# Four rearrangements in a three-stage transformer block: first norms, a block sum, key loads, and squares

**Profile.** How to read it: one execution, slowest core, us unless ns; L and a number is a source line. 1 busy time by engine, 2 the same in 40 slices (tenths; PEclk the granted TensorE clock), 3 DMA queues, 4 the chain that set the end, 5 groups by cost and what they waited for, 6 DMA issues and landing times.

```text
span 2696.9 us, 50935 instructions; the slowest of 8 cores (2680.1 to 2696.9 us)
## 1 busy us (share of the span) xinstructions
PE 2569.0 (95%) x16520; PEld 1269.1 (47%) x16520; DVE 1552.5 (58%) x2427; ACT 1343.3 (50%) x1742; POOL 1141.7 (42%) x1017
## 2 busy tenths in 40 slices
PE   4889999999999999999899999989899999999998
PEld 2334444444444444445465555554344444444443
DVE  6564674675574478786332222436656765765762
ACT  3350451352252245555799999975423532542531
POOL 5671582483372245343111000217725733752740
PEclk9999999999999999998999999999999999999999
DMA  5963453454446543437432222327734534544422
GB/s 169 215 219 125 175 207 134 164 196 157 149 174 155 142 129 123 134 98 177 111 96 72 83 85 86 113 89 227 238 129 161 191 144 154 192 152 155 177 99 102
DMA packets 114226, 397.47 MB, mean 147 GB/s; under 512 B 12848, under 2 KB 48304, under 8 KB 90928
## 3 DMA queue, kind: packets, MB, share of 16 engines
q1 hardware_dynamic: 106064, 377.35, 41.4%
q0 software_dynamic: 7904, 16.86, 3.9%
HBM read 343.00 MB, written 68.03 MB: 152 GB/s over the span
## 4 chain that ended last, share of the span: by engine, by line
PE 69%; ACT 8%; DMA 6%; POOL 5%; issue 5%; DVE 4%; SPq 2%; DVEq 0%; ACTq 0%; POOLq 0%
PE A_X L33 11%; PE C_X L33 11%; ACT D_PT L1446 8%; PE A_Y L317 7%; PE C_Y L317 7%; PE A_X L317 5%; PE A_Z L317 5%; PE C_Z L317 5%; PE D_pS L33 5%; PE C_X L317 4%; PE B_pP L33 3%; DMA A_stg<-f1w 3%; DMA C_stg<-f2w 2%; PE D_pY L33 2%; PE D_pO L33 2%
## 5 line engine op out<-in xcount | busy, mean ns | idle before, releaser
L1446 ACT ACTIVATE D_PT<-D_pS 128x1536 bf16<-128x1536 f32 (+2 forms) x384 | 492.3, 1350 | 56.0 <-PE D_pS L33 53.8
L33 PE MATMUL A_X<-A_W2h,A_aT 128*128 128x512 bf16 x1408 | 309.9, 379 | 0.1
L251 POOL TENSOR_TENSOR A_ring<-A_stg 128x1024 bf16<-128x1024 f32 x88 | 208.1, 2364 | 218.7 <-DMA A_stg<-f1w 144.6
L317 PE MATMUL C_Y<-C_S,C_ring 128*128 128x512 bf16 x1056 | 260.6, 381 | 16.9 <-DVE C_X L534 16.8
L317 PE MATMUL A_Y<-A_S,A_ring 128*128 128x512 bf16 x1056 | 260.5, 381 | 16.7 <-DVE A_X L534 16.6
L1319 POOL TENSOR_TENSOR D_rr<-D_ss,G_mhalf 128x4 f32<-128x4 f32 x64 | 65.3, 1021 | 465.2 <-DVE D_ss L1469 465.2
L251 POOL TENSOR_TENSOR C_ring<-C_stg 128x1024 bf16<-128x1024 f32 x88 | 208.1, 2365 | 107.4 <-PE C_Y L317 56.4
L33 PEld LDWEIGHTS D_pO<-D_V,D_PT 128*128 128x128 bf16 x4224 | 178.1, 98 | 85.8 <-issue 14.3
L33 PEld LDWEIGHTS A_X<-A_W2h,A_aT 128*128 128x128 bf16 x1408 | 136.4, 98 | 159.6 <-issue 1.2
L33 PE MATMUL D_pO<-D_V,D_PT 128*128 128x65 bf16 x4224 | 192.7, 194 | 3.8 <-issue 1.5
L33 PE MATMUL D_pS<-D_qc,D_Kb 70*128 70x512 bf16 (+3 forms) x672 | 178.7, 355 | 17.8 <-ACT D_PT L1446 17.4
(11 more groups left out here) (169 smaller groups left out, 4500.6 us busy)
## 6 DMA issues: line engine op xcount, KB each, us to landing
A_stg<-f1w SPq DMA_DIRECT2D x88, 1024.0 KB, 5.3
C_stg<-f2w SPq DMA_DIRECT2D x88, 1024.0 KB, 5.4
A_xres<-x SPq DMA_DIRECT2D x32, 512.0 KB, 4.1
x1s<-A_xres SPq DMA_DIRECT2D x32, 512.0 KB, 3.0
B_xin<-x1s SPq DMA_DIRECT2D x32, 512.0 KB, 6.9
D_xres<-x1s SPq DMA_DIRECT2D x32, 512.0 KB, 3.3
x2s<-D_xres SPq DMA_DIRECT2D x32, 512.0 KB, 3.0
C_xin<-x2s SPq DMA_DIRECT2D x32, 512.0 KB, 5.1
```

Of the source, the lines that this page charges most:

```text
L33: return e.matmul(out, lhsT=lhsT, rhs=rhs, start=first, stop=last)
L251: e.tensor_tensor(out=rg[:, 3:5, :, :], in0=st[:, 1, :, :].rearrange("p (m k) f -> p m k f", m=2), in1=st[:, :, 0:4, :], op=ALU.subtract). ...
L317: ins = e.matmul(out[n % 2][:, :], lhsT=rg[:, block, k, :], rhs=moving[:, k, :], start=first and k == 0, stop=k == 3, skip_group_check=True)
L1446: e.activation(out=self.PT[n % 3][:, 0:width], in_=self.pS[n % 2][:, 0:width], func=AF.Exp).then_inc(self.s_P, 1)
```

**Starting point.**

| what | value |
|---|---|
| median of 3 runs | 2696.67 us |
| lowest run | 2695.4 us |
| profiled execution | 2698.4 us |
| its span, slowest core | 2696.9 us (cores: 2680.1 to 2696.9) |
| TensorE matmul busy | 2569.0 us (95%) |
| VectorE, ScalarE, GpSimd busy | 1552.5, 1343.3, 1141.7 us |
| one exponential of 128x1536 on ScalarE (L1446) | 1350 ns, x384 |
| one square of 128x1024 on ScalarE (L416) with its read of the sum | 1.06 + 0.19 us |
| one GpSimd weight difference of 128x1024 (L251) | 2364 ns, x88 |
| one final scaling on VectorE, three SBUF operands, 128x1024 (L494) | 1306 ns, x32 |
| one last product of a unit, 128x512 (L512) | 680 ns, x88 |
| granted clock, share of full | 44 to 190 us: 0.95; 1262 to 1300 us: 0.81; 1900 to 1940 us: 0.91; 190 to 700 us: 1.00 |

**Task.**

```python
x = x + 0.5 * swiglu(rmsnorm(x, ffn1_norm_g), ffn1_w1, ffn1_w3, ffn1_w2)   # silu(h @ w1) * (h @ w3)) @ w2
x = x + hybrid_mixer(rmsnorm(x, mix_norm_g), ...)                          # gating heads and attention heads
x = x + 0.5 * swiglu(rmsnorm(x, ffn2_norm_g), ffn2_w1, ffn2_w3, ffn2_w2)
return rmsnorm(x, final_norm_g)
...
def forgetting_attention(q, k, v, f_logit, b_f):        # 8 heads of 64, causal, query blocks of 128
    F = cumsum(log_sigmoid(f_logit + b_f))
    logits = q k^T / sqrt(64) + F[t] - F[s]
    return softmax(logits) @ v
```

**Modification.** In stage A's opening, six row tiles are loaded before the first weights (four before), GpSimd norms all eight before it prepares weights, and ScalarE makes every second scaled bf16 row tile. In the units of A and C the fourth block sum (c22) goes to SBUF, into a double-buffered `r7`, in place of PSUM; it no longer waits for the silu of the first sum, and the first product of the unit after next waits for that silu in place of `m2`. The twelve loads of second weights are issued in units 1 to 17, two in every three, in place of units 2 to 13. In attention the keys and values of chunks 3 to 7 are loaded one chunk ahead, each after the queries of the chunk before, in place of all at the start. In the last attention chunk VectorE makes the eight squares of stage C's first rows in place of ScalarE.

```diff
+        self.r7 = [at("r7%d" % i, [128, 512], F32, o) for i, o in enumerate((tmp + 6144, (203776, 69760)[p]))]
...
-                if b == 0 and 2 <= f < 14:
-                    self.pool_w2(e, f - 2)
+                if b == 0 and 1 <= f < 19 and f % 3:
+                    self.pool_w2(e, 2 * (f // 3) + f % 3 - 1)
...
         if n >= 2:
-            e.wait_ge(F.m2, n - 1)
+            e.wait_ge(F.sil1, n - 1)
...
+    def act_hbf(self, e, rl):
+        r = self.g0 + rl
+        e.wait_ge(self.F.rstd, r + 1)
+        e.wait_ge(self.F.hbf, r)
+        if r >= 2:
+            e.wait_ge(self.F.tp, r - 1)
+        e.activation(out=self.hbf[r % 2][:, :], in_=self.xbuf(rl)[0][:, :], func=AF.Copy,
+                     scale=self.rstd[:, rl:rl + 1]).then_inc(self.F.hbf, 1)
+
+    def dve_sq(self, e, rl):
+        buf, sem, count = self.xbuf(rl)
+        e.wait_ge(sem, count)
+        e.wait_ge(self.F.sq, self.g0 + rl)
+        e.scalar_tensor_tensor(out=self.junk[:, :], in0=buf[:, :], scalar=1.0, in1=buf[:, :], op0=ALU.mult, op1=ALU.mult,
+                               accum_out=self.ssq[:, rl:rl + 1]).then_inc(self.F.sq, 1)
...
-        e.tensor_tensor(out=self.aTt[:, f, 512:1024], in0=self.sil[1][n % 2][:, :], in1=self.X[n % 2][:, :], op=ALU.mult).then_inc(self.F.m2, 1)
+        e.tensor_tensor(out=self.aTt[:, f, 512:1024], in0=self.sil[1][n % 2][:, :], in1=self.r7[n % 2][:, :], op=ALU.mult).then_inc(self.F.m2, 1)
...
-        e.tensor_tensor(out=self.r7[:, :], in0=v1[:, :], in1=Z[:, :], op=ALU.add).then_inc(F.r7, 1)
+        e.tensor_tensor(out=self.r7[n % 2][:, :], in0=v1[:, :], in1=Z[:, :], op=ALU.add).then_inc(F.r7, 1)
...
-        e.wait_ge(F.sil1, n + 1)
-        e.tensor_tensor(out=X[:, :], in0=self.r7[:, :], in1=Y[:, :], op=ALU.add).then_inc(F.c22, 1)
+        e.tensor_tensor(out=self.r7[n % 2][:, :], in0=self.r7[n % 2][:, :], in1=Y[:, :], op=ALU.add).then_inc(F.c22, 1)
...
-        for c in range(4, NCH):
-            self.sp_k(e, c)
-            self.sp_v(e, c)
         for n in range(self.N):
             for c in range(2, NCH):
                 if n == self.start_of(c - 1) + 1:
                     self.sp_q(e, c)
+                    if c < NCH - 1:
+                        self.sp_k(e, c + 1)
+                        self.sp_v(e, c + 1)
...
-            if n in self.sq_at:
-                after.act_norm(e, self.sq_at[n])
...
+            if n in self.sq_at:
+                after.dve_sq(e, self.sq_at[n])
...
-        for rl in range(4):
+        for rl in range(6):
             A.sp_load_x(e, rl)
         A.sp_load_w(e, 0)
...
-        for rl in range(4):
+        for rl in range(8):
             A.pool_norm(e, rl)
         A.pool_prep(e, 0)
-        for rl in range(4, 8):
-            A.pool_norm(e, rl)
...
-        for rl in range(4):
+        for rl in range(8):
             A.act_norm(e, rl)
+            if rl % 2 == 0 and rl > 0:
+                A.act_hbf(e, rl - 1)
         A.act_prep(e, 0)
...
-            if r < 7:
+            if r % 2 and r < 7:
                 A.dve_norm(e, r + 1)
             A.dve_evac(e, r)
```

**Forecast.** TensorE, busy 2569 of 2696.9 us, was taken as the bound, so only its idle stretches and their low clock could be saved; savings at four places were summed to 37 us, giving 2660 us, range 2636 to 2688 us.

**After the run.** Run time went down by 0.97%.

The changed kernel takes 2675.39 us by the median of five runs, 2670.85 us in the lowest, against 2696.67 us before. The ratio to the kernel before is 0.9903, with an interval of 0.9881 to 0.9925, which on 2696.67 us is 26 us less (20 to 32). The ratio leaves out runs in which one die ran at a lower clock; the median does not, so the two differ a little.

What follows compares the result with a forecast made beforehand.

Steps and rivals of the forecast that it cites:

- the opening: Start of stage A: norming all eight rows before the first weight preparation shortens TensorE's first wait, counted as 8 us.
- the first blocks: First block of each feed-forward stage: about half of TensorE's waits for the fourth sum return, 17 us, perhaps 4 of clock.
- the queries: Attention: TensorE's 8.4 us wait for queries behind ten key and value loads vanishes, with about 2 us of clock.
- the squares: Last attention chunk: eight squares leave ScalarE, where TensorE waits 9.4 us for the exponentials; about 6 us gained.
- The strongest way to the other side: Each unit's last product, reading two SBUF tiles, costs 0.3 us in 176 units, 53 us, ending near 2710 us; held unlikely.

**Why the prediction was right in direction and too large in size.**

I predicted 2660 us with a range of 2636 to 2688; the measured 2675.39 us lies in it, and the change is within 2%. The gain is 26 us by the ratio (0.9903) instead of 37 us, and of the four terms of the sum two held and two failed. The sum itself was wrong too: its terms, 8 us for the opening, 17 and 4 for the first blocks, 8.4 and 2 for the queries and 6 for the squares, add up to 45 us and not to 37, so that by its own terms the forecast was 2651 us and the miss 19 us.

**The main cause of the measured outcome is one transfer's place in SyncE's order.** Before, the queries of the third attention chunk were issued after ten key and value loads, each of which held SyncE for 2 to 4 us: they were issued at 1289.4 us, and TensorE, idle for 8.4 us, went on at 1304.2 us. With the key loads by chunk alone, the stretch from the first scores to the third chunk took 56.2 us instead of 67.4 us; with that single query load moved ahead and all ten loads left together, 56.0 us. I had counted 8.4 us and 2 us of clock; 11.4 us came. The clock part is visible: from 1262 to 1310 us the mean granted clock rose from 0.76 to 0.91 of full on core 1 and from 0.78 to 1.00 on core 6. The Trainium skill ("DMA: Bandwidth & Descriptors", section "Issuing engines are not separate DMA queues") calls the time in which a sequencer initiates a DMA usually small beside the DMA itself. Here an issue took 0.3 us where nothing was queued, but with loads queued back to back up to 4.28 us, beside 15.8 us from issue to landing of that load, and eleven issues in a row kept the query load back for 33 us.

**The second cause is the squares.** ScalarE's exponentials set the pace of the last chunk: before, ScalarE was busy with them and the squares for 118.7 of 120 us. Eight squares of 1.06 + 0.19 us went to VectorE, where one took 1.22 us, and in 120 us ScalarE made 88 exponentials instead of 83. I counted 6 us; 5.3 us came, and with the opening and squares alone on the kernel before the same stretch fell by 5.0 us. TensorE's wait for the exponentials fell from 9.4 to 5.4 us in 120 us of the last chunk.

**The term that failed is the first blocks of the feed-forward stages**, of which I expected half of 33.4 us of waits back, 17 us, and 4 us of clock. They gave nothing beyond the scatter: 22 units of A's first block took 151.2 us before and 154.6 after, those of C's 144.7 and 145.1, and profiles of unchanged units differ by 3 us. With the new opening and the old units, A's units ended at 192.1 us, with the new units at 189.6 us, 2.5 us that lie within the same scatter. I read the wait for the fourth sum as one that can be removed. It was only the place where a shortage showed. In these blocks ScalarE waits for weight transfers (36.0 us before, 42.6 us after, on one core, in the same 120 us), and everything behind its weight copy waits with it: first the silu and the sum that needs it, and, with the sum freed, the next unit's copy. The clock did rise, from 0.95 to 0.99 between 44 and 190 us on that core, and the units got no shorter for it. With the loads of second weights put back into units 2 to 13, the two blocks took 155.7 and 145.8 us, about the same; with the sum put back into PSUM, 157.4 and 144.1 us. With half of these loads left out they took 144.2 and 135.9 us, and ScalarE's wait fell from 42.6 to 27.5 us. So a load costs about 1.6 us wherever it stands, and spreading it does not return that. Why a load costs just that, the runs don't show.

**The opening was mis-sized.** I expected 8 us; the first product did come 7.2 us earlier, but the block's units ended only 4.3 us earlier, and with opening and squares alone 1.8 us; over three profiles with the old opening and four with the new one and all second weights the mean difference is 3.9 us, with a scatter of the same size. GpSimd's two preparations, moved behind all norms, now fall on VectorE's last sums (2.79 us for one of normally 0.42 us), and the second product waited 4.18 us for them. The products that now come earlier also ran at half the later pace: until 45.7 us four groups of four took 1.86 to 1.91 us each instead of 1.03 us. Behind that the block meets the same supply of weights.

**The strongest way to the other side did not come, though its premise did.** The last product of a unit, now with both operands in SBUF, took 1090 to 1128 ns instead of 680, more than the 0.3 us that I feared. The groups of VectorE in the changed kernel:

```profile
L535 DVE TENSOR_TENSOR C_aT<-C_sil,C_r 128x512 bf16<-128x512 f32 x88 | 99.3, 1128 | 0.0
L535 DVE TENSOR_TENSOR A_aT<-A_sil,A_r 128x512 bf16<-128x512 f32 x88 | 96.0, 1090 | 0.0
L530 DVE TENSOR_TENSOR C_aT<-C_sil,C_Y 128x512 bf16<-128x512 f32 x88 | 59.9, 681 | 0.7 <-DVE C_Y L522 0.7
```

The product with one operand in PSUM (L530) kept its 681 ns. Of the 176 products of L535 on this core, the 19 beside which no GpSimd instruction ran took 0.67 to 0.69 us; the others took 0.68 to 3.37 us, the longest in the first blocks; with the sum back in PSUM those blocks took 157.4 and 144.1 us against 154.6 and 145.1, so the long products did not hold them up. The added 75 us of VectorE's time (88 times 0.41 and 0.45 us) cost nothing where weights are ample, because VectorE had time to spare: in steady units it still waits 1.10 us for the first product sum of each unit, the same as before, the product itself takes 0.82 us there, and the 22 units of a later block of A take 132.1 us in both kernels. The Trainium skill ("SBUF — State Buffer", section "Who interferes with whom") has a VectorE instruction with two SBUF inputs contend with a GpSimd instruction that reads SBUF; the lines and the 19 products above agree.

**What to carry to other kernels.**

A wait names the place where a shortage shows, not the shortage: before counting it as a gain, follow the chain to the engine or the transfer that is late, and ask who else waits for it. An engine that issues DMAs is a queue in which each issue can take microseconds, so the transfer that is needed first goes first, whatever the total. When work moves earlier, look at what runs beside it at its new time.

**What the runs showed of the hardware that was not expected.**

- Issues of DMAs from one engine took 2.2 to 4.3 us each while ten loads of about half a megabyte were queued, and 0.3 us alone, so the query load behind them began 33 us after the first. An estimate: at the 210 GB/s that the core moved from 1252 to 1312 us, these ten loads and one more between them, 5.8 MiB, take about 29 us, so the issues went at about the pace of the transfers.
- Four products of 128x512 in the first unit of stage A took 1.87 us until 45 us and 1.03 us after, though the profile gives a granted clock of 1.00 there; before the change the first such group took 1.86, the second 1.55 and the third 1.03 us. The trace's record of the granted clock begins only at 45.7 us (45.6 us before the change), so a 1.00 ahead of it is no measurement. On all eight cores of both kernels the first product at full pace comes within 0.2 us of where that record begins, and the pace ahead of it, 0.43 us a product from start to start against 0.22 us, is that of the lower level, 1.2 instead of 2.4 GHz. It is one more part of the opening's loss, on these cores some 2 us (four groups of 0.84 us too much, against 0.83 and 0.52 us): the products start earlier, but at the low clock.
- The first block's units scatter by several microseconds between the cores of one execution (150.8 to 158.4 us in A in the changed kernel), while the later blocks of A lie within 0.6 us on all cores (132.1 to 132.7 us): a stretch that waits for transfers has to be read from several cores, and from more than one execution.
